# A hybrid encoder layer on eight cores: no barrier between the front and the merged stage, and the bias table made beside block 0

## The chip, the cores and the metric

The kernel runs on the 8 cores of one Trainium2 chip. Each core computes one sequence of the batch, and no core sends anything to another. The metric is the device time of the slowest core, in microseconds (us), as the median of several runs. The engines of a core are called by the names that the profile has: PE (TensorE, matmul), PEld (its weight loads), DVE (VectorE), ACT (ScalarE), POOL (GpSimd) and SP (SyncE, which here only issues loads and stores).

## The reference

One encoder layer on x of 8 x 4096 x 1024, float32:

```python
n = rms_norm(x, g)
q, k, v, xr, gr = split(n @ w_in)            # five parts of 512 columns each
# A: differential attention, 4 heads, two softmaxes of 64 dimensions a head
s1 = q1 @ k1.T / 8 + bias; s2 = q2 @ k2.T / 8 + bias   # T5 relative position bias, 32 buckets
o  = rms_norm((softmax(s1) - lam * softmax(s2)) @ v)
# B: conv of width 4 over xr, then two RG-LRU scans, forward and backward
a  = exp(-8 * sigmoid(W_r xc) * softplus(-lambda)); u = sqrt(1 - a*a) * sigmoid(W_i xc) * xc
y  = gelu(gr) * (scan_forward(a, u) + scan_backward(a, u))
h  = x + concat(o, y) @ w_out
h  = h + (silu(n2 @ w_gate) * (n2 @ w_up)) @ w_down    # n2 = rms_norm(h), 2816 columns
out = rms_norm(h)
```

The bias of a key depends on its distance to the query alone, so one vector of 1280 values a head (`gv`) holds all of it; the far values are constant on either side.

## The kernel before

The program is written engine by engine: each engine has its own list of instructions, and semaphores order them. It has three stages.

**Constants** (`pool_consts`, `sp_consts`, `pe_consts`, `dve_consts`, `act_consts`). POOL loads `wbd` (the gates' block-diagonal weights) and then w_in in ten pieces (two for each of X, G, K, Q, V), changed to bf16 on the way. SP loads the small parameters. PE multiplies `relb` with the one-hot `oh` to make the bias vector, DVE copies it, SP stores it to `gv_scr`, ACT takes its exponential, SP stores that to `gvx_scr` and loads the far values back as eight columns `farb`. Then comes a barrier of all engines.

**Front** (`sp_front`, `pe_front`, `act_front`, `dve_front`, `pool_front`). It goes over 8 blocks of 512 positions, with the recurrent branch one or two blocks behind. For each tile of 128 positions of x: SP loads it (`xt`, four buffers), ACT squares it, POOL makes the reciprocal root (`rstd`), DVE scales it (`nb`), PE turns it (`turn`), DVE copies it out (`nT`). In block 0 DVE also scales w_in by the norm's gain (`scale_weights`) before PE may use a kind of columns. PE then projects 20 groups a block, in the order X, G, K, Q, V (`project`); DVE and ACT copy them out, SP stores q, k, v and the gate to HBM. For the recurrent branch DVE convolves X, POOL makes the bf16 copy, PE makes the gates, ACT takes tanh and the decay (`s_exp`), POOL squares the decay into `W` (`square_of_decay`, which waits until the `u` stored two passes earlier has left `W`), ACT takes the roots (`roots`), DVE multiplies and scans forward. SP stores a, u and h, so its loop runs two passes beyond the 8 blocks. SP's last act is to wait for all stores. Then comes the second barrier.

**Merged stage** (`sp_main` to `pool_main`). 32 units (8 blocks of queries, from the last to the first, by 4 heads) of 32 key tiles make 1024 attention steps. In each step PE computes two score matmuls (`scores`), ACT the exponential (`exponentials`) and PE, two steps later, eight value matmuls (`values`). Steps near the diagonal (27 to 31 of the first unit) also take a DVE product with the unit's bias `strip`. A plan made beforehand adds pieces of the output projection and of the FFN to the steps of later blocks; the first piece in the plan is at step 41. Keys and values come in chunks of 8 steps with three buffers (`load_kv`), so chunks 0 to 2 are loaded ahead and chunk 3 only after step 9 in SP's own list. Before that SP has to issue `gfin`, four tiles of x (`hblk`), eight tiles for the backward scan (`load_lru`) and the first blocks of w_out (`load_pair`).

A queue of an engine is in order: an instruction that waits holds up all that stand behind it.

The tiles of a stage lie in memory from one end ("left") or the other ("right"), and a stage's tiles may lie where those of an earlier one were. PSUM has eight banks: the front has two for the turned tiles, four for projections (`pj`) and two for gates (`pg`); the merged stage has two for scores, three for outputs, three for the rest.

Of the kernel before, what the change touches and what calls it, by code (L numbers as in the profile page):

```python
# [14 lines left out]
P = 128  # L15
# [9 lines left out]
NH = 4  # L25
# [209 lines left out]
def pool_consts(k, pool):  # L235
    pool.dma_start(out=k.wbd[:], in_=k.wbd_d).then_inc(k.d_wbd, 16)
    for kind in KIND:
        c0 = COL0[kind]
        for j in range(0, DC, 4):
            pool.dma_start(out=k.win[:, j:j + 4, c0:c0 + 512],  # L240
                           in_=k.w_in_d.rearrange("(j p) n -> p j n", p=P)[:, j:j + 4, c0:c0 + 512]).then_inc(k.d_win[kind], 16)


def sp_consts(k, sp):
    sp.dma_start(out=k.prm[:], in_=k.prm_d).then_inc(k.d_prm, 16)
    sp.dma_start(out=k.lamv[:], in_=k.lamv_d).then_inc(k.d_prm, 16)
# [12 lines left out]
    sp.wait_ge(k.d_farb, 16 * 2 * NH)  # L259
    sp.wait_ge(k.d_prm, 48)  # L260


def pe_consts(k, pe):
    pe.wait_ge(k.d_rel, 32)
    for n in range(3):
        m = pe.matmul(k.ps_gv[:, n, 0:gv_cols(n)], lhsT=k.relb[:], rhs=k.oh[:, n * 512:n * 512 + gv_cols(n)], start=True, stop=True)
    m.then_inc(k.s_gvm, 1)


def dve_consts(k, dve):  # L270
# [52 lines left out]
def sp_front(k, sp):  # L323
    def load_x(m):
        if m >= XR:
            sp.wait_ge(k.s_nb, m - XR + 1)
        sp.dma_start(out=k.xt[m % XR][:], in_=k.x_d[m * P:(m + 1) * P, :]).then_inc(k.d_xt[m % XR], 16)

    for m in range(8):
        load_x(m)  # L330
    for b in range(NB + 2):
        if 2 <= b:
            sp.wait_ge(k.s_exp, 8 * (b - 1))
            sp.dma_start(out=k.a_s[:, :, blk(b - 2)], in_=k.A[:, NH:2 * NH, :]).then_inc(k.d_ast, 16)
            sp.wait_ge(k.s_u, b - 1)
            sp.dma_start(out=k.u_s[:, :, blk(b - 2)], in_=k.W[:, NH:2 * NH, :]).then_inc(k.d_ust, 16)
# [11 lines left out]
        if b < NB:  # L348
# [70 lines left out]
def act_front(k, act):  # L419
# [54 lines left out]
    for b in range(NB + 2):  # L474
# [15 lines left out]
def dve_front(k, dve):  # L490
# [95 lines left out]
    take_turned(3)  # L586
    scale_weights("X")
# [53 lines left out]
def pool_front(k, pool):  # L641
# [26 lines left out]

    own.link(pool.memset(k.mhalf[:], -0.5))
# [30 lines left out]
def main_tiles(k, st, left, psum):  # L700
# [27 lines left out]
    k.yb = left(st, "yb", [P, 4, TB], BF16)  # L728
    k.la = [left(st, "la%d" % i, [P, TB]) for i in range(2)]
    k.lu = [left(st, "lu%d" % i, [P, TB]) for i in range(2)]  # L730
    k.lh = [left(st, "lh%d" % i, [P, TB]) for i in range(2)]
    k.lg = [left(st, "lg%d" % i, [P, TB], BF16) for i in range(2)]
    k.hcar = left(st, "hcar", [P, 4])
# [100 lines left out]
def sp_main(k, sp):  # L834
# [6 lines left out]
    load_strip(k, sp, 1)  # L841
    sp.dma_start(out=k.gfin[:], in_=k.gfin_d).then_inc(k.d_gfin, 16)
# [51 lines left out]
def pe_main(k, pe):  # L894
# [89 lines left out]

    for step in range(PLAN.steps):
# [8 lines left out]
def act_main(k, act):  # L994
# [23 lines left out]

    for step in range(PLAN.steps):
# [6 lines left out]
def dve_main(k, dve):  # L1026
# [34 lines left out]
    def sum_squares(j, i, s, ph):  # L1061
        dve.wait_ge(k.s_free, group_at("D" if ph else "O", i, s, 1).n + 1)
        dve.scalar_tensor_tensor(out=k.junk[:], in0=k.hblk[:, s, :], scalar=1.0, in1=k.hblk[:, s, :], op0=ALU.mult, op1=ALU.mult,  # L1063
                                 accum_out=k.ss[:, j % 8:j % 8 + 1]).then_inc(k.s_ss, 1)

    def finish_norm(j, i, s, ph):
# [87 lines left out]
    dve.wait_ge(k.d_gfin, 16)  # L1154
# [57 lines left out]
def build_nc():  # L1212
# [5 lines left out]
    with es:  # L1218
# [45 lines left out]
        with contextlib.ExitStack() as st1:  # L1264
            k.wbd = right(st1, "wbd", [P, 16, P], BF16)
            k.win = right(st1, "win", [P, DC, D_IN], BF16)
            with contextlib.ExitStack() as st:
# [14 lines left out]
            with contextlib.ExitStack() as st:  # L1282
                k.xt = [right(st, "xt%d" % i, [P, D]) for i in range(XR)]
                k.nb = [right(st, "nb%d" % i, [P, D], BF16) for i in range(2)]
                k.junk = right(st, "junk", [P, D], BF16)
                k.stat = right(st, "stat", [P, 2 * NT])
                k.nT = [right(st, "nT%d" % i, [P, DC, TB], BF16) for i in range(2)]
# [15 lines left out]
                k.ptr = [psum(st, "ptr%d" % i, [P, DC, P], BF16) for i in range(2)]
                sp_front(k, sp)
                pe_front(k, pe)
                act_front(k, act)
                dve_front(k, dve)
                pool_front(k, pool)
# [81 lines left out]
```

## Time and profile before

| | us |
|---|---|
| median of 3 runs, slowest core | 2671.04 |
| lowest and highest of the 3 | 2670.18, 2678.2 |
| the profiled execution | 2671.53 |
| its span, first to last instruction (core 2) | 2670.5 |
| spans of its 8 cores | 2658.7 to 2670.5 |

The span is about 1.0 us shorter than the profiled execution's own time. All times in the trace count from the span's start on the core shown, core 2 (the slowest) if no other is named.

### The profile page before, as it was taken

How to read it: one execution, taken by the hardware profiler on the slowest of the kernel's cores; microseconds unless marked ns; L12 is line 12 of the kernel's file. 1: busy time of each engine (PE TensorE's matmuls, PEld its weight loads, DVE VectorE, ACT ScalarE, POOL GpSimd, SP SyncE). 2: the span in 40 equal slices, each digit the busy share in tenths (PEclk: the TensorE clock that was granted, in tenths of full speed). 3: DMA queues.
4: the chain of work that ended last, by engine and by line, in shares of the span. 5: the costliest groups of instructions: out<-in, count | busy, mean ns of one | idle time of the engine just before them, and what ended most of it. 6: DMA issues, size and time to landing. Idle time of an engine off the chain costs nothing.

```text
span 2670.5 us, 48908 instructions; the slowest of 8 cores (2658.7 to 2670.5 us)
## 1 busy us (share of the span) xinstructions
PE 2355.1 (88%) x17030; PEld 1225.6 (46%) x17030; DVE 1307.1 (49%) x1803; ACT 1475.3 (55%) x1597; POOL 278.6 (10%) x416
## 2 busy tenths in 40 slices
PE   1988878168899999999999999999998999999898
PEld 0433333035445555555555455555554555455443
DVE  1476776513354455445443544454545443544443
ACT  1366656468756655655665566555655665566210
POOL 1143343200000010001000100010000000000100
PEclk9999989579899999999999999999999999999999
DMA  8267985475544434533553445335433552443251
GB/s 155 72 164 174 194 181 149 128 201 143 176 120 136 136 113 136 150 105 123 144 150 102 131 141 156 107 122 149 144 106 87 162 157 91 120 136 111 65 141 63
DMA packets 319900, 356.53 MB, mean 134 GB/s; under 512 B 15400, under 2 KB 241832, under 8 KB 318672
## 3 DMA queue, kind: packets, MB, share of 16 engines
q1 hardware_dynamic: 312512, 328.22, 41.8%
q0 software_dynamic: 7152, 25.17, 6.6%
q8 instruction: 147, 2.41, 0.4%
q14 instruction: 89, 0.73, 0.1%
HBM read 319.67 MB, written 78.23 MB: 149 GB/s over the span
## 4 chain that ended last, share of the span: by engine, by line
PE 68%; DVE 3%; ACT 3%; issue 3%; SPq 2%; DMA 1%; POOL 0%; DVEq 0%; ACTq 0%; POOLq 0%
PE ps_x L974 24%; PE ps_o L926 15%; PE ps_x L980 12%; PE ps_s L913 11%; PE ps_x L965 4%; ACT sb_PT L1009 2%; DVE sb_PT L1089 1%; SPq L820 1%; ACT sb_P L1004 1%; PE ps_x L913 1%; PE ps_x L969 0%; SPq L807 0%; DVE sb_n2T L1044 0%; DVE sb_ga L1052 0%; DVE sb_oo L1099 0%
## 5 line engine op out<-in xcount | busy, mean ns | idle before, releaser
L1009 ACT ACTIVATE sb_PT<-ps_s,sb_farb 128x1024 bf16<-128x1024 f32 x788 | 879.1, 1116 | 597.7 <-PE ps_s L913 597.2
L974 PE MATMUL ps_x<-sb_n2T,sb_wr 128*128 128x512 bf16 x2816 | 704.4, 384 | 18.7 <-DVE sb_ga L1052 11.9
L926 PEld LDWEIGHTS ps_o<-sb_vr,sb_PT 128*128 128x128 bf16 x8192 | 544.3, 99 | 256.8 <-issue 64.0
L926 PE MATMUL ps_o<-sb_vr,sb_PT 128*128 128x129 bf16 x8192 | 648.1, 223 | 14.7 <-DVE sb_PT L1089 10.9
L913 PE MATMUL ps_s<-sb_qb,sb_kr 64*128 64x512 bf16 x1920 | 379.9, 391 | 96.3 <-DMA sb_vr<-v_s 46.9
L974 PEld LDWEIGHTS ps_x<-sb_n2T,sb_wr 128*128 128x128 bf16 x2816 | 235.9, 98 | 351.8 <-issue 143.3
L980 PE MATMUL ps_x<-sb_wd,sb_actT 128*128 128x512 bf16 x1408 | 348.0, 381 | 0.0
L1052 DVE SCALAR_TENSOR_TENSOR sb_ga<-sb_tg,ps_x 128x512 f32<-128x512 f32 x176 | 120.6, 685 | 463.4 <-ACT sb_tg L1017 463.3
L1089 DVE TENSOR_TENSOR sb_PT<-sb_P,sb_strip 128x1024 bf16<-128x1024 f32 x184 | 224.1, 1224 | 227.9 <-ACT sb_P L1004 169.1
L391 PE MATMUL ps_pj<-sb_nT,sb_win 128*128 128x512 bf16 x1024 | 246.2, 399 | 20.7 <-DVE sb_win L568 8.9
L1004 ACT ACTIVATE sb_P<-ps_s 128x1024 f32<-128x1024 f32 x172 | 176.4, 1025 | 158.3 <-PE ps_s L913 149.2
L980 PEld LDWEIGHTS ps_x<-sb_wd,sb_actT 128*128 128x128 bf16 x1408 | 118.7, 97 | 163.4 <-issue 54.2
L913 PEld LDWEIGHTS ps_s<-sb_qb,sb_kr 64*128 64x128 bf16 x1920 | 95.7, 92 | 206.1 <-issue 119.5
L391 PEld LDWEIGHTS ps_pj<-sb_nT,sb_win 128*128 128x128 bf16 x1024 | 103.4, 102 | 152.6 <-issue 47.4
L1017 ACT ACTIVATE sb_tg<-ps_x 128x512 f32<-128x512 f32 x176 | 103.8, 590 | 113.1 <-PE ps_x L974 113.1
L1058 DVE SCALAR_TENSOR_TENSOR sb_hblk<-ps_x,sb_hblk 128x512 f32<-128x512 f32 x64 | 44.1, 689 | 228.9 <-PE ps_x L980 228.9
L1056 DVE TENSOR_TENSOR sb_actT<-sb_ga,ps_x 128x512 bf16<-128x512 f32 x176 | 120.3, 684 | 18.2 <-PE ps_x L974 8.9
L1187 POOL TENSOR_SCALAR sb_rs<-sb_var 128x4 f32<-128x4 f32 x32 | 12.2, 383 | 1083.7 <-DVE sb_var L1117 1083.7
L1194 POOL TENSOR_SCALAR sb_rr<-sb_ss 128x1 f32<-128x1 f32 x64 | 17.3, 271 | 810.3 <-DVE sb_junkm L1063 810.3
L369 PE MATMUL ps_ptr<-sb_ident,sb_nb 128*128 128x128 bf16 x256 | 23.1, 244 | 73.3 <-DVE sb_nb L553 73.3
L1042 DVE TENSOR_TENSOR sb_hblk<-sb_hblk,ps_x 128x512 f32<-128x512 f32 x64 | 43.9, 685 | 86.9 <-PE ps_x L965 86.9
L667 POOL TENSOR_TENSOR sb_W<-sb_A 128x512 f32<-128x512 f32 x64 | 75.3, 1178 | 77.4 <-ACT sb_A L469 77.2
(99 smaller groups left out, 1824.9 us busy)
## 6 DMA issues: line engine op xcount, KB each, us to landing
sb_wr<-w_gate_b SPq DMA_DIRECT2D x88, 512.0 KB, 4.7
sb_wr<-w_up_b SPq DMA_DIRECT2D x88, 512.0 KB, 6.1
sb_vr<-v_s SPq DMA_DIRECT2D x128, 260.0 KB, 3.7
sb_kr<-k_s SPq DMA_DIRECT2D x128, 256.0 KB, 3.1
sb_strip<-gvx_scr SPq DMA_DIRECT2D x32, 576.5 KB, 6.2
sb_xt<-x SPq DMA_DIRECT2D x32, 512.0 KB, 7.3
sb_hblk<-x SPq DMA_DIRECT2D x32, 512.0 KB, 5.0
sb_wr<-w_out_b SPq DMA_DIRECT2D x32, 512.0 KB, 4.7
```

The lines of the kernel that those rows point to most:

```text
L391: m = pe.matmul(k.pj[n % 4][:], lhsT=lhs, rhs=rhs, start=(j == 0), stop=(j == DC - 1))
L913: m = pe.matmul(out[:, w, :], lhsT=kc[rows, cols], rhs=k.qb[u % 2][rows, :], start=True, stop=True)
L926: m = pe.matmul(out_region(k, r), lhsT=k.PT[g % NPT][:, w, s * P:(s + 1) * P], rhs=vc[:, kt % KT_CHUNK, 0:129], start=(kt == 0 and r % 3 = ...
L965: m = pe.matmul(bank(k, g), lhsT=lhs, rhs=slot[:].rearrange("p (e n) -> p e n", e=4)[:, e % 4, :], start=(e == 0), stop=(e == DC - 1))
L974: m = pe.matmul(bank(k, g), lhsT=slot[:].rearrange("p (j n) -> p j n", j=DC)[:, j, cols], rhs=k.n2T[:, j, :], start=(j == 0), stop=(j == D ...
L980: m = pe.matmul(bank(k, g), lhsT=k.actT[:, f, g.a * P:(g.a + 1) * P], rhs=k.wd[:, f, g.b * TB:(g.b + 1) * TB], start=(f == 0), stop=(f == ...
L1004: act.activation(out=k.P32[n % 2][:], in_=src, func=AF.Exp).then_inc(k.s_p, 1)
L1009: act.activation(out=k.PT[g % NPT][:], in_=src, func=AF.Exp, bias=k.farb[:, h, side:side + 1]).then_inc(k.s_p, 1)
L1017: act.activation(out=k.tg[m % 2][:], in_=bank(k, g), func=AF.Tanh, scale=0.5).then_inc(k.s_tanh, 1)
L1052: dve.scalar_tensor_tensor(out=k.ga[:], in0=k.tg[m % 2][:], scalar=1.0, in1=bank(k, g), op0=ALU.add, op1=ALU.mult).then_inc(k.s_free, 1)
L1056: dve.tensor_tensor(out=k.actT[:, g.a, :], in0=k.ga[:], in1=bank(k, g), op=ALU.mult).then_inc(k.s_free, 1)
L1089: dve.tensor_tensor(out=k.PT[g % NPT][:], in0=k.P32[NEAR_BEFORE[g] % 2][:], in1=k.strip[u % 2][:, J:J - TB:-1].unsqueeze(1).to_broadcast([ ...
```

## The change

Two edits. First, the constants' stage no longer makes the bias table, and its barrier now has only X, G and wbd ahead of it on POOL; the loads of K, Q and V are issued by POOL after it, as the first things of its front. SP issues the first four tiles of x ahead of the barrier. The bias inputs `relb` and `oh` are loaded after it; PE multiplies them behind the turns of block 0 and before its first projection (into the gates' banks), DVE copies the three parts out before it scales X's weights, SP stores the vector behind block 0's last store, ACT takes the exponential in its pass 1 behind the squares, and SP then stores that and loads the far values (`sp_bias`), all in front of block 1's stores.

Second, the barrier between front and merged stage is gone. The tiles of attention are laid over those of w_in, nT, x and nb, which are free once the last projection and the last turned tile are done, and each engine waits for just that. SP issues the first three chunks of keys and values, two query tiles and two strips (`sp_main_first`) in pass 8 of its front loop, after the last stores of q, k and v have landed and ahead of that pass's store of u; the rest of its loads still follow its wait for all stores. PE's first scores wait for the last copies out of the projections and for the last tanh.

```diff
-def pool_consts(k, pool):
-    pool.dma_start(out=k.wbd[:], in_=k.wbd_d).then_inc(k.d_wbd, 16)
-    for kind in KIND:
+def load_w_in(k, pool, kinds):
+    for kind in kinds:
...
+def pool_consts(k, pool):
+    load_w_in(k, pool, ("X", "G"))
+    pool.dma_start(out=k.wbd[:], in_=k.wbd_d).then_inc(k.d_wbd, 16)
...
 def sp_consts(k, sp):
...
-    sp.dma_start(out=k.relb[:], in_=k.relb_d).then_inc(k.d_rel, 16)
-    sp.dma_start(out=k.oh[:], in_=k.oh_d).then_inc(k.d_rel, 16)
+    for m in range(4):
+        load_x_first(k, sp, m)
+    sp.wait_ge(k.d_prm, 48)
...
+def sp_bias(k, sp):
+
     sp.wait_ge(k.s_gv, 3)
     sp.dma_start(out=k.gv_t.ap(), in_=k.gv_sb[:]).then_inc(k.d_gv, 16)
     sp.wait_ge(k.s_gvx, 1)
-    sp.dma_start(out=k.gvx_t.ap(), in_=k.gvx_sb[:]).then_inc(k.d_gv, 16)
+    sp.dma_start(out=k.gvx_t.ap(), in_=k.gv_sb[:]).then_inc(k.d_gv, 16)
     sp.wait_ge(k.d_gv, 32)
     for h in range(NH):
         for i, cc in enumerate((0, GV_LEN - 1)):
             src = bass.AP(tensor=k.gv_t, offset=h * GV_LEN + cc, ap=[[0, P], [1, 1]])
             sp.dma_start(out=k.farb[:, h, i:i + 1], in_=src).then_inc(k.d_farb, 16)
     sp.wait_ge(k.d_farb, 16 * 2 * NH)
...
+def pe_bias(k, pe):
     pe.wait_ge(k.d_rel, 32)
     for n in range(3):
-        m = pe.matmul(k.ps_gv[:, n, 0:gv_cols(n)], lhsT=k.relb[:], rhs=k.oh[:, n * 512:n * 512 + gv_cols(n)], start=True, stop=True)
-    m.then_inc(k.s_gvm, 1)
+        if n == 2:
+            pe.wait_ge(k.s_gv, 1)
+        pe.matmul(k.pg[n % 2][0:NH, 0:gv_cols(n)], lhsT=k.relb[:], rhs=k.oh[:, n * 512:n * 512 + gv_cols(n)], start=True,
+                  stop=True).then_inc(k.s_gvm, 1)
+
+
+def dve_bias(k, dve):
+    for n in range(3):
+        dve.wait_ge(k.s_gvm, n + 1)
+        dve.tensor_copy(out=k.gv_sb[:, n * 512:n * 512 + gv_cols(n)], in_=k.pg[n % 2][0:NH, 0:gv_cols(n)]).then_inc(k.s_gv, 1)
+
+
+def act_bias(k, act):
+    act.wait_ge(k.d_gv, 16)
+    act.activation(out=k.gv_sb[:], in_=k.gv_sb[:], func=AF.Exp).then_inc(k.s_gvx, 1)
...
 def sp_front(k, sp):
...
+    sp.dma_start(out=k.relb[:], in_=k.relb_d).then_inc(k.d_rel, 16)
+    sp.dma_start(out=k.oh[:], in_=k.oh_d).then_inc(k.d_rel, 16)
+    for m in range(4, 8):
         load_x(m)
     for b in range(NB + 2):
         if 2 <= b:
             sp.wait_ge(k.s_exp, 8 * (b - 1))
             sp.dma_start(out=k.a_s[:, :, blk(b - 2)], in_=k.A[:, NH:2 * NH, :]).then_inc(k.d_ast, 16)
+            if b == NB:
+                for sem in (k.d_kst, k.d_qst, k.d_vst):
+                    sp.wait_ge(sem, 16 * NB)
+                sp_main_first(k, sp)
             sp.wait_ge(k.s_u, b - 1)
...
+            if b == 0:
+                sp_bias(k, sp)
...
     for m in range(4):
         turn(m)
+    pe_bias(k, pe)
     pe.wait_ge(k.d_wbd, 16)
+    pe.wait_ge(k.s_gv, 3)
...
+        if b == 1:
+            act_bias(k, act)
...
     take_turned(3)
+    dve_bias(k, dve)
     scale_weights("X")
...
+    load_w_in(k, pool, ("K", "Q", "V"))
     own.link(pool.memset(k.mhalf[:], -0.5))
...
-def sp_main(k, sp):
+def sp_main_first(k, sp):
+
+    sp.wait_ge(k.s_fil, GROUPS * NB)
+    sp.wait_ge(k.s_nT, NT)
     load_unit(k, sp, 0)
     load_kv(k, sp, 0)
     load_strip(k, sp, 0)
...
+def sp_main(k, sp):
     sp.dma_start(out=k.gfin[:], in_=k.gfin_d).then_inc(k.d_gfin, 16)
...
+    pe.wait_ge(k.s_eva, evictions(GROUPS * NB - 1, ACT_KINDS))
+    pe.wait_ge(k.s_evd, evictions(GROUPS * NB - 1, DVE_KINDS))
+    pe.wait_ge(k.s_nT, NT)
+    pe.wait_ge(k.s_tr_g, 16 * NB)
     for step in range(PLAN.steps):
...
+    act.wait_ge(k.s_fil, GROUPS * NB)
+    act.wait_ge(k.s_nT, NT)
     for step in range(PLAN.steps):
...
-                nc.all_engine_barrier()
         with contextlib.ExitStack() as st:
             main_tiles(k, st, left, psum)
+            sp_front(k, sp)
...
```

## Rows read from the trace of the kernel before

**Rows 1.** The page: the chain that ended last, by engine.
```profile
PE 68%; DVE 3%; ACT 3%; issue 3%; SPq 2%; DMA 1%; POOL 0%; DVEq 0%; ACTq 0%; POOLq 0%
```

**Rows 2.** Stages: length, busy us (x count) by engine, PE clock, DMA share, GB/s.
```profile
0.00:45.30 45.30, 4.42 (x6) 0.60 (x6) 2.96 (x11) 3.06 (x5) 8.38 (x15) 1.00 1.01 136
...
541.00:566.00 25.00, 22.13 (x220) 13.30 (x220) 0.00 (x0) 24.23 (x25) 1.92 (x4) 0.90 1.00 231
566.00:582.00 16.00, 1.01 (x7) 0.60 (x8) 0.00 (x0) 0.65 (x2) 0.00 (x0) 0.62 0.81 262
```

**Rows 3.** Timeline of the start: start, length, engine, line, operation [idle before].
```profile
2.29 7.45 POOL L240 DMA_DIRECT2D sb_win<-w_in  x10
...
16.16 1.60 DVE L292 COPY sb_gv_sb<-ps_gv 4x512 f32<-4x512 f32 x3 [2.29 <-PE ps_gv L266]
...
45.35 0.10 POOL L669 MEMSET sb_mhalf<- 128x4 f32 x1 [35.61 <-POOLq L1281]
...
50.16 1.06 ACT L424 ACTIVATE sb_junk<-sb_xt 128x1024 bf16<-128x1024 f32 x1 [31.03 <-DMA sb_xt<-x]
...
52.50 0.76 DVE L553 TENSOR_SCALAR sb_nb<-sb_xt,sb_stat 128x1024 bf16<-128x1024 f32 x1 [7.01 <-POOL sb_stat L649]
...
55.47 1.06 ACT L424 ACTIVATE sb_junk<-sb_xt 128x1024 bf16<-128x1024 f32 x1 [0.33 <-DMA sb_xt<-x]
...
59.34 1.01 PE L369 MATMUL ps_ptr<-sb_ident,sb_nb 128*128 128x128 bf16 x8 [0.66 <-DVE sb_nb L553]
...
61.06 2.18 DVE L568 TENSOR_SCALAR sb_win<-sb_win,sb_prm 128x512 bf16<-128x512 bf16 x8
...
63.39 9.37 PE L391 MATMUL ps_pj<-sb_nT,sb_win 128*128 128x512 bf16 x32 [3.04 <-DVE sb_win L568]
```

**Rows 4.** Loads of w_in on core 2, from issue to landing.
```profile
DMA to landing us min/median/max: 11.4/22.5/35.7
```

**Rows 5.** The same loads on core 1.
```profile
DMA to landing us min/median/max: 11.1/23.1/36.9
```

**Rows 6.** Timeline of POOL on core 1: its first instruction behind the barrier.
```profile
46.58 0.10 POOL L669 MEMSET sb_mhalf<- 128x4 f32 x1 [36.84 <-POOLq L1281]
```

**Rows 7.** Timeline of ACT in blocks 1 and 2: a last and a first square.
```profile
130.75 1.06 ACT L424 ACTIVATE sb_junk<-sb_xt 128x1024 bf16<-128x1024 f32 x1
...
170.25 1.05 ACT L424 ACTIVATE sb_junk<-sb_xt 128x1024 bf16<-128x1024 f32 x1
```

**Rows 8.** The eight loads of farb, from issue to landing.
```profile
DMA to landing us min/median/max: 6.6/8.2/11.9
```

**Rows 9.** Timeline of SP's queue at the second join.
```profile
469.55 0.36 SPq L357 DMA_DIRECT2D v_s<-sb_vst  x1
...
479.93 0.52 SPq L336 DMA_DIRECT2D u_s<-sb_W  x1
...
525.59 0.51 SPq L339 DMA_DIRECT2D h_s<-sb_H  x1
531.14 0.34 SPq L794 DMA_DIRECT2D sb_qb<-q_s  x1
...
539.62 0.43 SPq L842 DMA_DIRECT2D sb_gfin<-gfin  x1
...
572.01 1.68 SPq L787 DMA_DIRECT2D sb_kr<-k_s  x1
```

**Rows 10.** Timeline of ACT at the second join.
```profile
512.19 3.71 ACT L447 ACTIVATE sb_W<-sb_W 128x2048 f32<-128x2048 f32 x2
539.92 1.28 ACT L1009 ACT_TABLE_LOAD   x1 [24.02 <-PE ps_s L913]
...
581.76 1.11 ACT L1009 ACTIVATE sb_PT<-ps_s,sb_farb 128x1024 bf16<-128x1024 f32 x1 [15.35 <-PE ps_s L913]
```

**Rows 11.** Timeline of POOL at the end of the front.
```profile
499.31 4.37 POOL L667 TENSOR_TENSOR sb_W<-sb_A 128x512 f32<-128x512 f32 x3
...
509.78 1.04 POOL L667 TENSOR_TENSOR sb_W<-sb_A 128x512 f32<-128x512 f32 x1 [0.76 <-ACT sb_A L469]
```

More of the change, by code:

```diff
@@ L247, in sp_consts, with load_x_first @@
     sp.dma_start(out=k.ident[:], in_=k.ident_d).then_inc(k.d_prm, 16)
-    sp.dma_start(out=k.relb[:], in_=k.relb_d).then_inc(k.d_rel, 16)
-    sp.dma_start(out=k.oh[:], in_=k.oh_d).then_inc(k.d_rel, 16)
+    for m in range(4):
+        load_x_first(k, sp, m)
+    sp.wait_ge(k.d_prm, 48)
+def load_x_first(k, sp, m):
+    if m >= XR:
+        sp.wait_ge(k.s_nb, m - XR + 1)
+        sp.wait_ge(k.s_sq, m - XR + 1)
+    sp.dma_start(out=k.xt[m % XR][:], in_=k.x_d[m * P:(m + 1) * P, :]).then_inc(k.d_xt[m % XR], 16)
+def sp_bias(k, sp):
     sp.wait_ge(k.s_gv, 3)
@@ L289, in dve_consts @@
                                scalar2=None, op0=ALU.mult))
-    dve.wait_ge(k.s_gvm, 1)
-    for n in range(3):
-        dve.tensor_copy(out=k.gv_sb[:, n * 512:n * 512 + gv_cols(n)], in_=k.ps_gv[:, n, 0:gv_cols(n)]).then_inc(k.s_gv, 1)
 def act_consts(k, act):
@@ L324, in load_x @@
     def load_x(m):
[L325 to L329, printed above, removed]
+        load_x_first(k, sp, m)
+    sp.dma_start(out=k.relb[:], in_=k.relb_d).then_inc(k.d_rel, 16)
+    sp.dma_start(out=k.oh[:], in_=k.oh_d).then_inc(k.d_rel, 16)
+    for m in range(4, 8):
         load_x(m)
@@ L710, in main_tiles @@
     k.gfin = left(st, "gfin", [P, D])
-    k.junk = left(st, "junkm", [P, D], BF16)
+    k.junk2 = left(st, "junkm", [P, D], BF16)
     k.ss = left(st, "ss", [P, 8])
     k.rr = left(st, "rr", [P, 8])
+    k.yb = left(st, "yb", [P, 4, TB], BF16)
+    k.la = [left(st, "la%d" % i, [P, TB]) for i in range(2)]
+    k.lu = [left(st, "lu%d" % i, [P, TB]) for i in range(2)]
+    k.lh = [left(st, "lh%d" % i, [P, TB]) for i in range(2)]
+    k.lg = [left(st, "lg%d" % i, [P, TB], BF16) for i in range(2)]
+    k.hcar = left(st, "hcar", [P, 4])
     k.qb = [left(st, "qb%d" % i, [P, TB], BF16) for i in range(2)]
@@ L727, in main_tiles @@
     k.mixA = left(st, "mixA", [P, NH, TB], BF16)
[L728 to L733, printed above, removed]
     k.ps_s = psum(st, "s", [P, 2, TB])
@@ L1075, in finish_norm @@
             m = 4 * i + s
+            if m == 0:
+                dve.wait_ge(k.d_gfin, 16)
             if m >= 2:
@@ L1153, in dve_main @@
         ends.setdefault(step + 2, []).append((j, i, s, ph))
-    dve.wait_ge(k.d_gfin, 16)
+    dve.wait_ge(k.s_fil, GROUPS * NB)
     for step in range(PLAN.steps):
@@ L1264, in build_nc @@
         with contextlib.ExitStack() as st1:
+            k.win = right(st1, "win", [P, DC, D_IN], BF16)
+            k.nT = [right(st1, "nT%d" % i, [P, DC, TB], BF16) for i in range(2)]
+            k.xt = [right(st1, "xt%d" % i, [P, D]) for i in range(XR)]
+            k.nb = [right(st1, "nb%d" % i, [P, D], BF16) for i in range(2)]
             k.wbd = right(st1, "wbd", [P, 16, P], BF16)
-            k.win = right(st1, "win", [P, DC, D_IN], BF16)
             with contextlib.ExitStack() as st:
@@ L1300, in build_nc @@
                 k.vst = [right(st, "vst%d" % i, [P, NH, 4, VW], BF16) for i in range(2)]
+                k.relb = right(st, "relb", [32, 4])
+                k.oh = right(st, "oh", [32, GV_LEN])
+                k.gv_sb = right(st, "gv_sb", [NH, GV_LEN])
+                k.ptr = [psum(st, "ptr%d" % i, [P, DC, P], BF16) for i in range(2)]
                 k.pj = [psum(st, "pj%d" % i, [P, TB]) for i in range(4)]
                 k.pg = [psum(st, "pg%d" % i, [P, TB]) for i in range(2)]
[L1303 to L1308, printed above, removed]
-                nc.all_engine_barrier()
         with contextlib.ExitStack() as st:
             main_tiles(k, st, left, psum)
+            sp_front(k, sp)
+            pe_front(k, pe)
+            act_front(k, act)
+            dve_front(k, dve)
+            pool_front(k, pool)
             sp_main(k, sp)
```

15 lines of the change are left out of this document (1 added, 14 removed).

## The prediction

> **What bounds the kernel now.** I read the page first, its chain that ended last: TensorE carries 68% of the span [rows 1], so most of the 2670.5 us is matmul time that this change does not touch. A change of two joins can only give back time in which TensorE waits at a join, so I then asked for busy times by stage. The reader is to see two holes [rows 2]: before 45.30 us TensorE works 4.42 us, and from 566 to 582 us it works 1.01 us of 16, although the 25 us ahead of that were full (ScalarE 24.23 us busy with 25 instructions, so about 1.0 us a step). The timelines then tell what ends each hole.
>
> **The first join, as it is.** The first projection starts at 63.39 us [rows 3]. The bias table is ready early (last VectorE copy ends near 17.8 us), yet the first instruction behind the barrier comes at 45.35 us. What was it waiting for? GpSimd issues ten loads of w_in from 2.29 us on, 0.745 us each, so the last begins at 2.29 + 9 x 0.745 = 9.0 us; the longest takes 35.7 us to land [rows 4], which I take to be the last: 44.7 us. On core 1 the longest takes 36.9 us [rows 5], to 45.9 us, and the barrier opens at 46.58 us [rows 6]. So on both cores it opens 0.7 us after the last w_in load lands: I read it as a barrier that waits for GpSimd's own loads, not for the bias table.
>
> **The first join, changed.** Ahead of the barrier five loads of GpSimd are left (X, G, wbd), and four tiles of x are read beside them.
> - The loads. The first w_in load lands at 2.29 + 11.4 = 13.7 us [rows 4], and nine more by 44.7 us: 3.44 us each. X now goes ahead of wbd, one place earlier: 10.3 us. The fifth load lands at 10.3 + 4 x 3.44 = 24.0 us.
> - The x tiles. Squares of tiles 0 and 3 start at 50.16 and 55.47 us, each released by its load [rows 3]: 1.77 us a tile, 7.1 us for four. The mean busy share of the DMA engines is 1.01 in this stage [rows 2], so I add them in full: 31.1 us, and the barrier opens at 31.8 us. If they hid wholly it would open at 24.7; were their price double, at 38.9.
> - From the barrier to the first scaled tile of x: 52.50 - 45.35 = 7.15 us before. Now x is there already, but GpSimd first issues the six loads of K, Q and V (6 x 0.745 = 4.5 us) and then its memsets and the first reciprocal root, which from the end of the first square took about 1.3 us: 5.8 us.
> - From there to the last turn: 6.84 us before (59.34 - 52.50); without the waits for x about 6.0.
> - From the last turn to the first projection: 4.05 us before. The bias matmuls now stand between (4.42 us [rows 2], behind a turn of 1.01 us), and VectorE scales X's weights only after the last bias copy (some 0.6 us), that is 6.0 us behind the start of the turn in place of 1.72: +4.3 us. The bias inputs are issued at the barrier, 11.8 us ahead of their use, so their load is hidden; without that cover it would cost its landing time.
>
> First projection: 31.8 + 5.8 + 6.0 + 4.05 + 4.3 = 52.0 us, **11.4 us earlier** (18.5 to 4.3 by the bounds on x).
>
> The page "DMA: Bandwidth & Descriptors" of the Trainium skill (section "Anatomy of one DMA — SWDGE (gpsimd) path") fits such a load as 2.0 us plus its bytes at 436 GB/s; a w_in load reads 1 MiB, so my estimate from it is 2.4 us a load beyond the fixed part, against 3.44 us in the trace. By the page the five loads and x would end 6 us sooner and the time would be 2638 us; I go by the rows.
>
> **Block 1.** SyncE now carries the table's way out behind block 0's last store: it waits for ScalarE's exponential, which stands behind the squares of block 1 (the last starts at 130.75 us, ends with its accumulator near 132 [rows 7]). The exponential is one ScalarE instruction of 1280 columns: from 1.06 us for 1024 columns about 1.3 us; its table load would have come with the first decay anyway. I take 1 us lost. Behind SyncE's wait stand block 1's stores and x tiles 12 to 15, the first of which ScalarE squares at 170.25 us. If the table's store and the eight far-bias loads each need the longest landing seen, 11.9 us [rows 8], SyncE is free near 132 + 3 + 11.9 + 5 + 11.9 = 164 us, and a tile lands in about 5 us: 169, just in time. With the median 8.2 it is some 8 us clear. Value 0, upper bound 5 us.
>
> **The second join, as it is.** SyncE stores the last h at 525.59 us, waits for it and the barrier, and issues the first attention load at 531.14, the other loads from 539.62 on, and the fourth chunk of K at 572.01 us [rows 9]. ScalarE ends the front at 515.9 us, loads its table at 539.92 after 24.02 us of waiting, runs 24 steps and stands again until 581.76, 15.35 us, for the fourth chunk [rows 10]. VectorE is needed only from step 27 on (near diagonal), so its scans until 525.6 us hold nothing up.
>
> **The second join, changed.** SyncE issues the first three chunks, strips and queries in its pass 8, when the last v store (issued at 469.55) has landed: near 476 us. ScalarE then starts right after the roots, 515.9 + 1.3 = 517.2 in place of 541.2, **24.0 us earlier**, and reaches step 24 near 541.4. But the fourth chunk is still issued behind gfin, four x tiles, eight recurrent tiles and four blocks of w_out, and these still wait for the last h store, whose time nothing moved: they start near 530.7. By the tiles' shapes, 2.96 MB of first loads, 6.25 MB of others and 0.5 MB for the chunk went from 531.14 to about 581 us, 9.7 MB in 50 us. Now 6.75 MB go: 35 us, landing at 566, so step 24 runs at 566 in place of 581.76: **16 us of the 24 stay**. Bounds: if the first loads were all gone by 539.62, the rest needs its full 41 us and only 10 stay; if the chunk comes before 541.4, all 24.
>
> In SyncE's queue the ten loads now stand ahead of block 6's u store, issued at 479.93 us before [rows 9]. Issuing them took 8.5 us, so it goes out near 484.5, and 4 MB from 476 on at the 0.19 MB a us found above land near 497. GpSimd overwrites u from 499.31 us on, and its last square is at 509.78 [rows 11]; a square of 1.04 us lets it catch up until about 503.5. So nothing is lost; past that, each us delays the roots, the last h store and the fourth chunk by one. Upper bound 4 us. The later waits of the first attention block count steps, so they move along.
>
> **Sum.** 11.4 - 1 + 16 = 26.4 us of the profiled 2671.53 us (span 2670.5, 1.0 us around it); the median shown is 0.5 us lower. 2671.04 - 26.4 = **2644 us**.
>
> **Rivals.**
> - The fourth chunk is not late (the loads behind the barrier drain faster without the first set): 11.4 - 1 + 24, 2637 us. For: 15.35 us of wait is shorter than the queue's 41. Against: 6.25 MB in 11 us would be needed. 0.12.
> - The barrier does not wait for GpSimd's loads; then it opens near 14 us by the constants, x and X's weights bind near 21 us, and the first projection starts near 38 us: 25 us there, 2630. Against: two cores with the same 0.7 us. 0.10.
> - SyncE's two new places cost their bounds (x late by 5 us in block 1, u store late by 4): 2653. 0.14.
> - The gain does not arrive: x's loads cost their double (4.3 us left) and the fourth chunk comes no earlier, since its loads start with the same last store as before: 2671 - 4.3 + 1 = 2668, within 0.3%. 0.05.
> - Slower: K's weights, now loaded after the barrier, come too late. VectorE, in order, waits for them near 52.0 + 9.4 + 2.2 = 63.6 us [rows 3], with edges, convolutions and the next turns queued behind. They land near 31.8 + 11.4 + 3.4 = 46.6 (54 if four x tiles go between). It decides from 63.6 on, and ends above the old time only if they land after about 90 us, 58 us from issue, where the longest w_in load took 36.9. 0.04. The Trainium skill's page "SBUF — State Buffer" (section "SBUF: two separate sides") says that GpSimd cannot write its loads' descriptors while VectorE holds the shared port; that would lengthen just these loads. No row shows it: w_in is loaded here while VectorE is idle.
>
> **How the numbers follow.** The forecast has 0.55, and its own range is 2636 to 2652 (10 to 24 at the second join, 4 to 18 at the first, not both at an end). Over the rivals on both sides 8 in 10 lie in 2630 to 2656. A measurement here tells 0.3% (8 us) from no change: faster 0.91 (first four cases), same 0.05, slower 0.04.
>
> **What would show it.** First memset behind the barrier near 32 us and 0.7 us after wbd lands; first projection near 52; ScalarE's first exponential about 24 us closer to the last projection; a wait at step 24 of some 24 us for the fourth chunk; step 24 some 26 us earlier than 581.76; behind it the same 2089 us to the end. The prediction is wrong if the barrier opens before wbd lands, if ScalarE does not stand at step 24, or if GpSimd or VectorE wait for u or K's weights.

## The result and the profile after

The changed kernel takes **2643.2 us** (median of 5 runs, lowest 2641.77) against 2673.79 us for the kernel before on the same chip; the ratio is **0.9883 [0.9868, 0.9898]**. On the 2671.04 us shown before that is 2639.8 us (2635.8 to 2643.8), a gain of 31 us (27 to 35), where 26.4 were forecast. Ratios, and the single times below, leave out executions in which the four cores of one die were granted a lower clock and took longer; e2's profile is such an execution, so only a core of the other die is read from it.

The page after, its span and its chain by engine. The shares add up to 99%, those of [rows 1] to 80%, because the chain of before goes back only to the second barrier (its first piece is at 531.14 us). So the two cannot be compared share by share.

```profile
span 2640.7 us, 48941 instructions; the slowest of 8 cores (2629.5 to 2640.7 us)
...
PE 76%; DVE 9%; issue 7%; ACT 4%; POOL 1%; SPq 1%; DMA 1%; DVEq 0%; ACTq 0%; POOLq 0%
```

The slowest core was core 2 before and is core 3 now, so sizes are better read as means over the eight cores, each from its own timeline (us from the span's start):

| event | before | after | earlier by |
|---|---|---|---|
| DVE's first instruction behind the barrier | 45.9 | 29.9 | 16.0 |
| first projection | 63.2 | 49.1 | 14.1 |
| block 0's v store | 111.3 | 95.5 | 15.7 |
| block 7's v store | 466.3 | 450.0 | 16.3 |
| last h store | 522.3 | 507.7 | 14.6 |
| first attention exponential | 536.2 | 499.4 | 36.8 |
| `gfin`, first of the rest of SP's loads | 535.3 | 518.3 | 17.0 |
| exponential of step 24 | 577.5 | 546.0 | 31.5 |
| end of the span | 2665.7 | 2634.9 | 30.8 |

So the front gives 16.3 us (by block 7's v store), the second join 31.5 - 16.3 = 15.2, and of the sum 0.7 is lost behind step 24 (2088.2 us from there to the end before, 2088.9 after).

Below, the stages of core 3 (length, busy us of PE, PEld, DVE, ACT and POOL, clock, DMA share, GB/s), against [rows 2]: the hole at the start ends near 30 us instead of 45, attention's first 25 steps begin at 498.8, and the second hole is longer than before (22 us against 16), since the steps start earlier than their fourth chunk does.

```profile
0.00:30.80 30.80, 0.00 (x0) 0.00 (x0) 1.36 (x8) 1.80 (x4) 3.93 (x9) 1.00 0.85 160
498.80:523.80 25.00, 22.18 (x220) 13.32 (x220) 8.20 (x6) 24.21 (x25) 1.92 (x4) 0.90 0.75 177
524.00:546.00 22.00, 0.92 (x6) 0.51 (x7) 0.00 (x0) 0.23 (x2) 0.00 (x0) 0.58 0.91 285
```

The timeline of the start, core 3, answers to [rows 3]. Four w_in pieces and `wbd` stand ahead of the barrier on POOL, six w_in pieces are its first issues behind it, and the bias matmuls (L283) stand between the last turn and the first projection.

```profile
1.57 3.20 POOL L239 DMA_DIRECT2D sb_win<-w_in  x4 [0.89 <-PEq L1327]
...
4.73 0.58 POOL L245 DMA_DIRECT2D sb_wbd<-wbd  x1
...
30.85 0.06 DVE L614 MEMSET sb_H<- 128x4 f32 x1 [22.23 <-PEq L1327]
...
31.20 4.46 POOL L239 DMA_DIRECT2D sb_win<-w_in  x6 [25.89 <-POOLq L1327]
...
37.02 0.75 DVE L586 TENSOR_SCALAR sb_nb<-sb_xt,sb_stat 128x1024 bf16<-128x1024 f32 x1 [6.11 <-POOL sb_stat L683]
...
41.98 1.01 PE L398 MATMUL ps_ptr<-sb_ident,sb_nb 128*128 128x128 bf16 x8 [0.32 <-DVE sb_nb L586]
...
42.92 4.42 PE L283 MATMUL ps_pg<-sb_oh,sb_relb 32*4 32x512 f32 x6
...
47.79 2.17 DVE L601 TENSOR_SCALAR sb_win<-sb_win,sb_prm 128x512 bf16<-128x512 bf16 x8
...
50.11 8.57 PE L420 MATMUL ps_pj<-sb_nT,sb_win 128*128 128x512 bf16 x32 [2.77 <-DVE sb_win L601]
```

DMA issues of core 3 (KB each, median us from issue to landing) for `wbd`, the last two u stores, the casts that POOL issues between them, and the last h store:

```profile
sb_wbd<-wbd POOLq DMA_DIRECT2D x1, 512.0 KB, 25.6
...
u_s<-sb_W SPq DMA_DIRECT2D x1, 1024.0 KB, 18.4
...
w_down_b<-w_down POOLq DMA_DIRECT2D x4, 256.0 KB, 6.0
u_s<-sb_W SPq DMA_DIRECT2D x1, 1024.0 KB, 12.3
...
h_s<-sb_H SPq DMA_DIRECT2D x1, 1024.0 KB, 10.9
```

`wbd` is issued at 4.73 us and lands 25.6 later, at 30.3; the barrier opens at 30.85, and on all eight cores 0.5 to 0.6 us after `wbd` has landed. Last, the chain of work that ended last, followed back through the second join (start, length, what): the h store lands 10.95 us after its issue, SP issues the rest, issuing the four blocks of w_out (L842) takes it 10.4 us, the chunk's K and V go out behind them, and PE's scores follow the landing. In [rows 9] the fourth chunk went out at 572.01.

```profile
507.18 10.95 DMA h_s<-sb_H
...
518.40 0.34 SPq L883
...
525.08 0.39 SPq L842
...
535.56 2.21 SPq L822
...
537.82 7.03 DMA sb_vr<-v_s
...
545.09 0.61 PE ps_s L954 x2
```

On ACT, core 3, the same place [rows 10]: the roots, the table's load with no wait, the first exponential at 498.82, and step 24 behind 21.77 us of idleness.

```profile
493.80 3.71 ACT L478 ACTIVATE sb_W<-sb_W 128x2048 f32<-128x2048 f32 x2
497.53 1.28 ACT L1054 ACT_TABLE_LOAD   x1
498.82 1.12 ACT L1054 ACTIVATE sb_PT<-ps_s,sb_farb 128x1024 bf16<-128x1024 f32 x1
...
545.85 1.12 ACT L1054 ACTIVATE sb_PT<-ps_s,sb_farb 128x1024 bf16<-128x1024 f32 x1 [21.77 <-PE ps_s L954]
```

### The profile page after: what moved, and what is told of

Read it like the earlier page. It is cut to its first block, busy times and chain, and to the rows that moved or that the text cites. A ratio compares the mean times of both kernels' runs of the same rounds, so it can differ in the third digit from the quotient of the medians.

```text
span 2640.7 us, 48941 instructions; the slowest of 8 cores (2629.5 to 2640.7 us)
## 1 busy us (share of the span) xinstructions
PE 2362.7 (89%) x17030; PEld 1230.3 (47%) x17030; DVE 1307.7 (50%) x1803; ACT 1477.6 (56%) x1597; POOL 278.0 (11%) x416
## 4 chain that ended last, share of the span: by engine, by line
PE 76%; DVE 9%; issue 7%; ACT 4%; POOL 1%; SPq 1%; DMA 1%; DVEq 0%; ACTq 0%; POOLq 0%
PE ps_x L1015 25%; PE ps_o L967 16%; PE ps_x L1021 12%; PE ps_s L954 11%; PE ps_pj L420 6%; PE ps_x L1006 4%; ACT sb_PT L1054 2%; DVE sb_XC L575 2%; DVE sb_H L562 1%; DVE sb_PT L1138 1%; DVE sb_XC L571 1%; PE ps_x L1010 1%; ACT sb_P L1049 1%; DVE sb_kst L538 0%; PE ps_x L954 0%
## 5 line engine op out<-in xcount | busy, mean ns | idle before, releaser
L1243 POOL TENSOR_SCALAR sb_rr<-sb_ss 128x1 f32<-128x1 f32 x64 | 17.3, 271 | 814.0 <-DVE sb_junkm L1110 814.0
```

## The experiments

The theory had three parts: the barrier opens when POOL's own loads have landed; the two joins add; step 24 waits for the fourth chunk, which stands in SP's list behind loads that nobody needs yet. The edits are shown against the changed kernel.

**e1, e2: each join alone.** e1 puts the second barrier back and issues the first attention loads behind it:

```diff
 sp_front:
-            if b == NB:
-                for sem in (k.d_kst, k.d_qst, k.d_vst):
-                    sp.wait_ge(sem, 16 * NB)
-                sp_main_first(k, sp)
 the stages:
+            nc.all_engine_barrier()
+            sp_main_first(k, sp)
             sp_main(k, sp)
```

> The changed kernel with the second barrier put back (and the first attention loads behind it). Theory: the two joins add up. The first projection of the changed kernel comes 14 us earlier than before and block 0's last store 16 us, so this run gains 16 us: about 2655 us, with step 24 still standing some 15 us for the fourth chunk. Rival: the joins hang together, so that the early start is lost in the loads behind the barrier (2666 us or more), or gives nearly all of the 31 us (2645 us or less).

Ratio to before 0.9935 [0.9919, 0.9952], that is -17.4 us. The last h store is at 506.0 (mean), the first exponential at 520.0, step 24 at 562.1: the front's gain alone arrives.

e2 restores the constants' stage of before (all w_in and the bias table ahead of the barrier, x behind it) and keeps the second join's new order:

```diff
 pool_consts:
-    load_w_in(k, pool, ("X", "G"))
     pool.dma_start(out=k.wbd[:], in_=k.wbd_d).then_inc(k.d_wbd, 16)
+    load_w_in(k, pool, KIND)
 sp_consts:
-    for m in range(4):
-        load_x_first(k, sp, m)
+    sp.dma_start(out=k.relb[:], in_=k.relb_d).then_inc(k.d_rel, 16)
+    sp.dma_start(out=k.oh[:], in_=k.oh_d).then_inc(k.d_rel, 16)
+    sp_bias(k, sp)
...
```

> The changed kernel with the constants' stage of before: bias table and all of w_in ahead of the first barrier, x behind it. Theory: only the second join's gain is left, 31 - 16 = 15 us: about 2656 us; the first projection is back near 63 us, and step 24 stands some 21 us for the fourth chunk. Rival: 2666 us or more, or 2645 us or less, if the joins hang together.

0.9934 [0.9914, 0.9954], -17.6 us; on core 4 the first exponential comes at 513.49 and step 24 at 561.74, after a wait of 22.33. The product of the two ratios is 0.9869, beside 0.9883 for both together: the joins add, within the intervals.

**e3: the fourth chunk not behind the rest.** `gfin`, the four tiles of x and the blocks of w_out are issued in the loop over steps; the loads for the backward scan stay:

```diff
 sp_main:
-    sp.dma_start(out=k.gfin[:], in_=k.gfin_d).then_inc(k.d_gfin, 16)
-    for s in range(4):
-        load_x(k, sp, 0, s)
...
-    load_pair(k, sp, 0)
-    load_pair(k, sp, 1)
...
     for step in range(PLAN.steps):
+        if step == 48:
+            sp.dma_start(out=k.gfin[:], in_=k.gfin_d).then_inc(k.d_gfin, 16)
+        if step in (52, 56, 60, 64):
+            load_x(k, sp, 0, (step - 52) // 4)
+        if step in (72, 88):
+            load_pair(k, sp, (step - 72) // 16)
```

> The changed kernel with gfin, four x tiles and four blocks of w_out (4.5 MB of the 6.25 MB) issued at steps 48 to 88 instead of ahead of the fourth chunk. Theory: step 24 stands for the bytes queued ahead of its chunk. SyncE starts these loads near 518 us, 1.75 MB and the chunk are left, at 0.22 MB a us about 10 us: step 24 runs near 529 us instead of 546, the wait falls from 21 to about 5 us and the time to about 2627 us. Rival: the chunk is late because SyncE starts late and a chunk itself takes long to land; then step 24 stays at 540 us or later and the time at 2637 us or more.

0.9844 [0.983, 0.9859], 10.4 us better than the change. Step 24 comes at 531.0 (mean) behind 4.67 us of wait, in place of 546.0 behind 21.1. SP's queue and ACT on core 3:

```profile
504.92 0.51 SPq L366 DMA_DIRECT2D h_s<-sb_H  x1
515.51 0.33 SPq L855 DMA_DIRECT2D sb_la<-a_s  x1
...
519.29 0.32 SPq L822 DMA_DIRECT2D sb_kr<-k_s  x1
```

```profile
526.74 1.11 ACT L1055 ACTIVATE sb_PT<-ps_s,sb_farb 128x1024 bf16<-128x1024 f32 x1 [4.82 <-PE ps_s L955]
```

The chunk goes out 3.8 us after the first load behind the h store, where it was 17.2 (535.56 - 518.40). So the cause of the wait is shown. Step 24 comes 15.0 us sooner, although this profile's front was 2.2 us later, but 3.0 us come back behind it (2091.9 to the end). They come back at step 80 (steps 72 to 88 take 21.3 us in the mean, 16.8 in the change): PE waits there for a later chunk on all eight cores, 2.5 to 4.7 us, where the change has such a wait on three (0.4, 0.4 and 2.2). On core 3:

```profile
594.12 0.61 PE L955 MATMUL ps_s<-sb_qb,sb_kr 64*128 64x512 bf16 x2 [2.46 <-DMA sb_vr<-v_s]
```

SP issues that chunk at 577.75, between a moved tile of x (577.10) and the first moved blocks of w_out (578.79). That these are what makes it late was not tested.

**e4: X alone ahead of the first barrier.** G and `wbd` go behind it, and PE's wait for `wbd` to the first gates:

```diff
 pool_consts:
-    load_w_in(k, pool, ("X", "G"))
-    pool.dma_start(out=k.wbd[:], in_=k.wbd_d).then_inc(k.d_wbd, 16)
+    load_w_in(k, pool, ("X",))
 pool_front:
-    load_w_in(k, pool, ("K", "Q", "V"))
+    load_w_in(k, pool, ("G", "K", "Q", "V"))
+    pool.dma_start(out=k.wbd[:], in_=k.wbd_d).then_inc(k.d_wbd, 16)
...
```

> The changed kernel with only X's two loads on GpSimd ahead of the first barrier (G, K, Q, V and wbd behind it, wbd waited for at the first gates). Theory: the barrier opens 0.7 us after GpSimd's last load ahead of it has landed. Two loads and four x tiles: 10.3 + 3.4 + 7.1 + 0.7 = about 21.5 us in place of 30; GpSimd then issues nine loads instead of six (2.3 us more), so the first projection comes 6 us earlier, near 43 us. Rival: something else opens the barrier (x's landing, the constants): it stays where it is in the changed kernel, or falls to the constants' end near 9 us.

The barrier opens at 19.9 us (mean), 10.0 sooner, and the first projection comes at 41.2, 8.0 sooner, of which 5.9 are left at the last v store; one execution took 2637.6 us. Core 3:

```profile
1.57 1.72 POOL L239 DMA_DIRECT2D sb_win<-w_in  x2 [0.89 <-PEq L1328]
...
20.27 0.06 DVE L614 MEMSET sb_H<- 128x4 f32 x1 [11.73 <-PEq L1328]
```

Nothing that another engine needs at the barrier was moved, only POOL's loads: it waits for these. Here X's second load lands at 19.8 us, 0.5 ahead of the opening. The four tiles of x, which SP loads ahead of the barrier, are not what it waited for in the change: the last of them lands at 18.1 us there (18.8 here), 12.7 ahead of the opening. Three loads fewer are worth 10.0 us, 3.3 each, as the 3.44 of the prediction's rows. The Trainium skill's page "DMA: Bandwidth & Descriptors", section "Anatomy of one DMA — SWDGE (gpsimd) path", gives 2.0 us plus bytes at 436 GB/s, from which I estimate 2.4 for the bytes of one load (1 MiB); here the measurement decides.

**e5: no first barrier at all.** e4, with the constants' small tiles given their own memory, so that the barrier can go:

```diff
-                pool_consts(k, pool)
-                ...
-                nc.all_engine_barrier()
+            pool_consts(k, pool)
+            ...
```

> The changed kernel without the first barrier (the constants' three tiles get a place of their own; GpSimd issues X, G, K, Q, V, wbd one after the other). Theory: what opened that barrier was GpSimd's loads, and behind it GpSimd's six issues; without it the first projection waits for X's weights and four x tiles (landed near 19 us in the run with X alone ahead), then some 4 us of turns, 5 us of bias and 2.2 us of scaling: near 30 us in place of 49, and 18 us carry to the end: about 2625 us. Rival: the loads behind X, no longer held back by the barrier, delay X or x, or K's weights come too late for VectorE: first projection at 40 us or later, or the gain lost in block 0; 2635 us or more.

Two executions took 2628.18 and 2633.72 us; no interval came of two. The first projection is at 30.6 us (mean), 18.5 sooner than in the change, and 17.3 of it reach the last v store. On core 3 what it waits for last is now the bias table and DVE's scaling behind it. The turns ahead of these still wait for x, whose fourth tile lands at 19.0 us:

```profile
23.36 4.42 PE L282 MATMUL ps_pg<-sb_oh,sb_relb 32*4 32x512 f32 x6
30.55 8.55 PE L419 MATMUL ps_pj<-sb_nT,sb_win 128*128 128x512 bf16 x32 [2.76 <-DVE sb_win L601]
```

**e6: all of it.** e5 and e3, and the fourth chunk ahead of SP's wait for the last stores:

```diff
 end of sp_front:
+    sp.wait_ge(k.s_pv, KT_CHUNK)
+    load_kv(k, sp, KVR)
     for sem in (k.d_ast, k.d_ust, k.d_hst, k.d_kst, k.d_qst, k.d_vst, k.d_gst):
...
```

> The run without the first barrier and the run with gfin, x and w_out behind the fourth chunk put together, and the fourth chunk issued when eight value steps are done, ahead of the wait for the front's stores. Theory: the gains add: 18 us at the start, 10 us as measured for the moved loads, and the 4.7 us of wait that step 24 still had in that run: about 2610 us, and no wait over 2 us at step 24. Rival: with the fourth chunk in time another load is late next (the fifth chunk, or the recurrent tiles at step 40): a wait of 3 us or more between steps 32 and 48 and 2617 us or more.

**0.977 [0.9748, 0.9791]**, 2609.6 us on the scale of 2671.04: the fastest version shown. ACT has no wait at step 24. Later chunks are late next: PE waits at step 48 on five of the eight cores, 2.9 to 4.9 us, and, as in e3, at step 80 on seven, 2.2 to 7.2 us. Core 1:

```profile
537.81 0.61 PE L958 MATMUL ps_s<-sb_qb,sb_kr 64*128 64x512 bf16 x2 [4.94 <-DMA sb_vr<-v_s]
...
584.41 0.61 PE L958 MATMUL ps_s<-sb_qb,sb_kr 64*128 64x512 bf16 x2 [7.18 <-DMA sb_vr<-v_s]
```

**e7: why the h store lands so late.** The forecast had SP's rest start 5.1 us after the last h store; it started 10.5 after. POOL's first four casts of w_down, tied to attention's step 0, now fall on these stores. e7 ties them to step 24:

```diff
-            pool.wait_ge(k.s_p, step + 1)
+            pool.wait_ge(k.s_p, max(step, 24) + 1)
```

> The changed kernel with GpSimd's first four casts of the merged stage issued after exponential 24 instead of after the first. Theory: in the changed kernel these 2 MB of reads and 1 MB of writes fall on the last stores of u and h, so that from the last h store's issue to SyncE's next load pass 10.5 us (mean of 8 cores) instead of some 5; with the casts later it is near 5.5 us and step 24 runs some 4 us earlier. Rival: the stores land late for another reason (ScalarE and VectorE write at the same time, or block 7's own stores queue up): it stays near 10 us.

The rest starts 5.5 us after the h store, and step 24 comes 33.1 us after it, where it was 38.3. The store itself on core 3:

```profile
h_s<-sb_H SPq DMA_DIRECT2D x1, 1024.0 KB, 4.9
```

So the casts are what slows it (10.9 us in the change). The DMA queues of core 3 in the change (packets, MB, share of 16 engines; q0 is POOL's, q1 SP's), first from 500 to 507 us and then from 507 to 519, tell how: while the casts move, nothing of the u store issued at 502.18 does, and then it and the h store share the next 11 us.

```profile
q0 software_dynamic: 102, 0.95, 88.1%
...
q1 hardware_dynamic: 2, 0.00, 0.2%
...
q1 hardware_dynamic: 1054, 2.09, 63.4%
q0 software_dynamic: 26, 0.10, 4.5%
```

But the stretch behind step 24 grows from 2088.9 to 2096.0 us, and the one execution took 2649.98: the casts' cost was moved, not removed. On core 3 POOL issues these four casts at 546.05 and step 32's four at 556.82; from 545 to 577 us its queue takes 47.9% of the DMA engines, and PE waits for a chunk at step 48:

```profile
576.89 0.61 PE L954 MATMUL ps_s<-sb_qb,sb_kr 64*128 64x512 bf16 x2 [4.74 <-DMA sb_vr<-v_s]
```

All eight cores wait there (2.2 to 5.6 us) and again at step 80 (1.3 to 5.1), where in the change four wait at step 48 (1.5 to 3.2) and three at step 80.

**e8: the u store first.** The first attention loads go behind block 6's u store in pass 8 of `sp_front`:

```diff
+            sp.wait_ge(k.s_u, b - 1)
+            sp.dma_start(out=k.u_s[:, :, blk(b - 2)], in_=k.W[:, NH:2 * NH, :]).then_inc(k.d_ust, 16)
             if b == NB:
...
-            sp.wait_ge(k.s_u, b - 1)
-            sp.dma_start(out=k.u_s[:, :, blk(b - 2)], in_=k.W[:, NH:2 * NH, :]).then_inc(k.d_ust, 16)
```

> The changed kernel with the first attention loads issued behind the u store of pass 8 instead of ahead of it. Theory: in the changed kernel the u store lands late enough for GpSimd to wait for it, and from block 7's v store to the last h store it takes 57.7 us (mean of 8 cores) instead of 56.0 before; with the u store first it is 56.0 again, and the first loads still land in time for the first exponential. Rival: the 1.7 us come from something else and stay.

Last v to last h store is 56.0 us again, as before, where the change has 57.7. POOL, core 3, in the change and then in e8:

```profile
482.38 4.93 POOL L701 TENSOR_TENSOR sb_W<-sb_A 128x512 f32<-128x512 f32 x4 [1.46 <-DMA u_s<-sb_W]
```

```profile
484.39 4.37 POOL L701 TENSOR_TENSOR sb_W<-sb_A 128x512 f32<-128x512 f32 x3
```

The wait of 1.46 us is gone (it was 7.32 on core 5 of the change); the h store still lands late (10.9 us to SP's next load). The profiled execution took 2648.49, so a gain of 1.7 us in the total is not shown.

**e9: the bias table behind X's projections.**

```diff
 pe_front:
-    pe_bias(k, pe)
...
+            if b == 0 and idx == 3:
+                pe_bias(k, pe)
 dve_front:
-    dve_bias(k, dve)
     scale_weights("X")
...
             scale_weights("G")
+            dve_bias(k, dve)
             scale_weights("K")
...
```

> The changed kernel with the three bias matmuls behind block 0's four X projections (and their copies between the scaling of G's and of K's weights) instead of ahead of the first projection. Theory: ahead of it they cost what stands between the last turn and the first projection, 8.1 us in the changed kernel against 4.1 before; moved, the first projection comes some 4 to 5 us earlier (near 45 us instead of 49.1, mean of 8 cores), of which about 3 us stay, since TensorE waits 3 us for G's weights there anyway: block 0's v store near 92.5 us instead of 95.5. Rival: the first projection waits for X's weights or TensorE runs its projections slower without the bias matmuls ahead of them, so that block 0 ends where it did.

The first projection comes at 44.7 (mean), 4.4 sooner, and block 0's v store 2.8 sooner; one execution took 2639.99. Core 3:

```profile
43.83 9.49 PE L420 MATMUL ps_pj<-sb_nT,sb_win 128*128 128x512 bf16 x32 [3.04 <-DVE sb_win L603]
53.25 1.88 PE L283 MATMUL ps_pg<-sb_oh,sb_relb 32*4 32x512 f32 x4
```

**e10: e6 with e8 and e9.** No new edit.

> The run of all three (no first barrier, gfin, x and w_out behind, the fourth chunk early) with the bias matmuls behind X's projections and the u store of pass 8 ahead of the first attention loads. Theory: what these two gave alone adds to 0.977 of the time before: 3 us and 1.7 us less, about 2605 us. Rival: without the first barrier X's weights are what the first projection waits for, so moving the bias gives nothing, and 2610 us stays.

Its first projection is at 26.4 and its last v store at 430.2, 3.4 before e6's, and step 24 comes 6.0 us before e6's, but the three executions compared spread from 2610.7 to 2634.92, ratio 0.9823 [0.976, 0.9886]: not shown to be better than e6.

## Why the prediction came out as it did

On its own base of 2671.04 us the forecast was a gain of 26.4 us, and 31 (27 to 35) were measured. That 2644 lies 0.8 us from the median of 2643.2 says little, since the kernel before took 2673.79 beside it. The mechanisms of both joins are as the forecast put them. Several sizes missed, some in opposite directions, and one wait came that it had named as a sign of being wrong (POOL's for u).

- **The barrier waits for POOL's loads.** Shown, by the `wbd` load that lands 0.5 to 0.6 us ahead of the opening and by e4. It opens at 29.9 against 31.8 forecast: in the forecast's sum, some 5 of the 7.1 us added for the x tiles would be left.
- **From barrier to first projection.** First scaled tile 6.2 us behind it (5.8 forecast), last turn 5.0 later (6.0), first projection 8.1 after that (8.35). In all 49.1 against 52.0, a gain of 14.1 in place of 11.4. The bias table's 4.3 us measured 4.4 in e9.
- **Block 0** gained another 1.6 us by its v store, which was not forecast. It goes with the granted clock. From the first projection to block 0's v store a core takes 44.8 to 45.6 us where TensorE was granted 1.00 (2.4 GHz) throughout, and 50.0 to 50.4 us where the mean was 0.90, that is with two stretches at 1.2 GHz in it. Six cores of the change's profile are of the first kind and two of the second; before, two and three, with three between (0.96, 47.6 to 47.9 us). Core 2 and core 3 of the change (stage, length, busy us of PE, PEld, DVE, ACT and POOL, clock, DMA share, GB/s):

```profile
48.72:99.01 50.29, 44.44 (x197) 19.44 (x198) 19.27 (x49) 12.89 (x21) 3.77 (x8) 0.90 0.42 110
...
50.11:95.07 44.96, 39.11 (x197) 18.21 (x198) 19.27 (x49) 12.80 (x21) 3.76 (x8) 1.00 0.51 129
```

  Block 0 takes 46.4 us in the mean there and 48.0 before; the other profiles with this front take 45.5 (e1), 47.6 (e3), 47.5 (e7) and 46.6 (e8). So the size changes from one execution to the next, and whether the change has a part in it stays open.
- **Block 1: 1 us lost, bound 5.** Nothing was lost (gain 15.7 us at block 0's v store, 15.9 at block 1's). SP's wait is real: on core 3 it holds up block 1's stores until 125.86 us, but its last store is on schedule. The far values land in 2.2 us each, at a DMA share of 0.08; the 11.9 of [rows 8] was the price in a full queue (a share of 1.13 from 18 to 30 us on core 2).

```profile
116.20 0.26 SPq L269 DMA_DIRECT2D gvx_scr<-sb_gv_sb  x1
120.01 3.65 SPq L274 DMA_DIRECT2D sb_farb<-gv_scr  x8
125.86 0.52 SPq L369 DMA_DIRECT2D g_s<-sb_Gb  x1
...
136.94 0.38 SPq L384 DMA_DIRECT2D v_s<-sb_vst  x1
```

- **The u store: "nothing is lost", bound 4.** This step failed. The store took 18.4 us to land with the first attention loads beside it, POOL waited on six of the eight cores (1.5 to 7.3 us), which the prediction had named as a sign of being wrong, and the last h store came 1.7 us later; e8 takes both away. The bound held, the value did not.
- **First exponential 24.0 us earlier** than the front's shift: measured 20.5 (36.8 - 16.3). The 24.0 was core 2's, whose first exponential stood 15.6 us behind the last h store before, where the mean of the eight is 13.9; that is 1.7 us, and the u store's delay is the other 1.7. Now the first exponential comes 8.4 us ahead of the last h store.
- **The rest of SP's loads start 5.1 us after the last h store.** This step failed too: 10.5. The casts tied to step 0 moved with the attention and fell on the last stores (e7). The forecast let the steps' own loads move along, but did not ask what they would meet.
- **35 us from there to step 24.** Measured 27.7, 0.244 MB/us for the 6.75 MB in place of 0.194. The rate came from a stretch in which POOL's four casts moved too, which the count of 9.7 MB left out. On core 2 before, from 539.6 to 573 us, POOL's queue (packets, MB, share of 16 engines) had

```profile
q0 software_dynamic: 128, 1.05, 21.9%
```

  of the DMA engines, which is 7.3 of 33.4 us; in the change it moves nothing between 518.4 and 545 us on any core, since these casts ran near 500 us. The term was 7.6 us too dear, the one above 5.4 and the u store 1.7 us too cheap; so they nearly cancel and the join keeps 15.2 us against 16. The first two come largely of one oversight, as the same casts left this stretch and fell on the stores (the end of the first loads left it too, and the two were not told apart); that the rest comes out so small is luck.
- **Behind step 24** all moves along: 2088.9 us against 2088.2.
- **The rivals.** A chunk that is not late: there was a wait of 21 us. A barrier that opens without POOL's loads: no, by e4. Late K weights: no. DVE scales G and K back to back on core 3, with no wait:

```profile
59.39 4.28 DVE L601 TENSOR_SCALAR sb_win<-sb_win,sb_prm 128x512 bf16<-128x512 bf16 x16
```

SP's new places cost part of what that rival priced (1.7 of 9 us, at the u store alone). The gain arrived at both joins (e1, e2).

## What to carry to other kernels

A barrier that opens just behind the landing of an engine's own loads waits for all loads ahead of it in that engine's list; what that engine must not wait for belongs behind the barrier, and by e4 each such load was worth 3.3 us. When a join is taken away, list what was tied to its far side (casts, first loads) and what was in flight on its near side (stores), since they now meet; and look in the loading queue for the transfer needed first that stands behind those needed last. An estimate of a long queue's drain should be made from a stretch with just those bytes in it, and another engine's transfers counted. When one late load has been helped, look for the next one behind it (here the chunks for steps 48 and 80).

## What the runs showed of the hardware

- The barrier's opening follows POOL's last load by 0.5 to 0.7 us (30.3 to 30.85 on core 3; 0.7 in [rows 4 to 6]), and moves with it: 19.9 us with two loads ahead of it, 29.9 with five.
- Loads of 512 bytes each took 2.2 us at a DMA share of 0.08 and 6.6 to 11.9 us [rows 8] at one of 1.13.
- A 1 MiB store from SP took 4.9 us with nothing beside it (e7) and 10.9 us when 1 MB of casts from POOL held up the store ahead of it; a u store beside the first attention loads took 18.4 us.
- Issuing itself slowed down in a full queue: SP needed 0.3 to 0.4 us for most loads, and 10.4 us for the four blocks of w_out (525.08 to 535.5 in the chain after).
- Two stretches at 1.2 GHz in block 0 cost 5 us: 50.0 to 50.4 us in place of 44.8 to 45.6 at 2.4 GHz.
